# A state recurrence on VectorE with paired operations and one table of waves, and 3 idle products in place of 7

### What does this kernel compute?

```python
lam_bar = jnp.exp(lam * dt)
b_bar = ((lam_bar - 1.0) / lam)[:, :, None] * b_mat
bu = jnp.einsum('gph,blgh->blgp', b_bar, u32.astype(jnp.complex64))
a = jnp.broadcast_to(lam_bar, bu.shape)
_, states = lax.associative_scan(combine, (a, bu), axis=1)
y = jnp.real(jnp.einsum('ghp,blgp->blgh', c_mat, states)) + d_skip.astype(f32) * u32
```

### Which lines change?

VectorE works on two halves at once: `waves` holds sine, cosine and negated sine of a block side by side, so that the pairs (sine, cosine) and (cosine, negated sine) are each one operand of 2 x 272 columns, and the other operand is repeated by a zero stride. Four products become two, two sums one, and so on behind the scans. The real and the imaginary state lie in one tile. The next block's turn is issued ahead of this block's state. `fraction(i + 2)` writes in place and stands behind the first sum of iteration i. ScalarE's `sines_of` makes a third table. Its loop is as before. Ahead of the first projection `keep_warm(7, 7)` is `keep_warm(3, 7)`.

```diff
--- before.py
+++ after.py
@@ -157,12 +157,13 @@
         B0 = 3 * PC
         NT = TOK
         work = [at(ringf, B0 + i * NT, NT) for i in range(17)]
-        turns, rnd, frac = work[0:2], work[2:4], work[4:6]
-        sinT, cosT, rot = work[6:8], work[8:10], work[10:14]
+        turns, rnd = work[0:2], work[2:4]
+        waves = [at(ringf, B0 + 6 * NT, 3, NT), at(ringf, B0 + 17 * NT + 5120, 3, NT)]
+        turned = [at(ringf, B0 + (10 + 2 * j) * NT, 2, NT) for j in range(2)]
+        back = [at(ringf, B0 + 4 * NT, 2, SEQ), at(rout, 512, 2, SEQ)]
         absf, zre, zim = work[14:17]
         H0 = B0 + 17 * NT
-        xre = [at(ringf, H0 + i * SEQ, SEQ) for i in range(8)]
-        xim = [at(ringf, H0 + (8 + i) * SEQ, SEQ) for i in range(8)]
+        xstate = [at(ringf, H0 + 2 * i * SEQ, 2, SEQ) for i in range(8)]
         bre = at(ringf, H0, ST, 16)
         bim = at(ringf, H0 + 256, ST, 16)
         bb = [at(ringf, H0 + 512 + 256 * i, ST, 16) for i in range(4)]
@@ -523,9 +524,11 @@
                     act.wait_ge(s["xs5"], i - 1)
                 if i >= 1:
                     act.wait_ge(s["sines"], i)
-                link(f(absf, frac[i % 2], ACT.Abs))
-                f(sinT[i % 2], frac[i % 2], ACT.Sin, scale=-TWO_PI)
-                f(cosT[i % 2], absf, ACT.Sin, scale=-TWO_PI, bias=zero_c[:, 1:2]).then_inc(s["sines"], 1)
+                link(f(absf, rnd[i % 2], ACT.Abs))
+                sin, cos, less_sin = (waves[i % 2][:, j, :] for j in range(3))
+                f(sin, rnd[i % 2], ACT.Sin, scale=-TWO_PI)
+                f(less_sin, rnd[i % 2], ACT.Sin, scale=TWO_PI)
+                f(cos, absf, ACT.Sin, scale=-TWO_PI, bias=zero_c[:, 1:2]).then_inc(s["sines"], 1)
 
             n_proj = [0]
 
@@ -745,7 +748,7 @@
             for j in range(3):
                 last = tr(ps[4][:, j * ST:(j + 1) * ST], s5r[:, j, :], ST)
             last.then_inc(s["s5rows_turned"], 1)
-            keep_warm(7, 7)
+            keep_warm(3, 7)
             n_proj = [0]
 
             def proj_tile(n, m):
@@ -799,7 +802,7 @@
                     for j in range(4):
                         r = 32 * j
                         o = ps[6 + t // 2][r:r + 32, (t % 2) * SEQ:(t % 2 + 1) * SEQ]
-                        last = mm(o, blk[:, 2 + c, t, r:r + 32], (xre, xim)[c][(4 * t + j) % 8], c == 0, c == 1)
+                        last = mm(o, blk[:, 2 + c, t, r:r + 32], xstate[(4 * t + j) % 8][:, 1 - c, :], c == 0, c == 1)
                 last.then_inc(s["ysum"], 1)
 
             tiles = list(PROJ)
@@ -1283,9 +1286,7 @@
             def fraction(i):
 
                 dve.wait_ge(s["ph"], i + 1)
-                if i >= 2:
-                    dve.wait_ge(s["sines"], i - 1)
-                stt(frac[i % 2], rnd[i % 2], MAGIC, turns[i % 2], SU, SU).then_inc(s["rounded"], 1)
+                stt(rnd[i % 2], rnd[i % 2], MAGIC, turns[i % 2], SU, SU).then_inc(s["rounded"], 1)
 
             dve.wait_ge(s["bload"], 32)
             dve.wait_ge(s["consts"], 16)
@@ -1314,42 +1315,41 @@
             fraction(1)
 
             z = slice(META, TOK)
-            for i in range(ST):
+            twice = lambda v: v.unsqueeze(1).to_broadcast([P, 2, v.shape[1]])
+            sin_cos, cos_less = ([w[:, j:j + 2, :] for w in waves] for j in range(2))
+
+            def turn(i):
+
                 re, im = ps[2 + 2 * (i % 2)][:, 0:TOK], ps[3 + 2 * (i % 2)][:, 0:TOK]
-                sn, co = sinT[i % 2], cosT[i % 2]
                 dve.wait_ge(s["bu"], i // 2 + 1)
                 dve.wait_ge(s["sines"], i + 1)
+                tt(turned[0], twice(im), sin_cos[i % 2], MU)
+                tt(turned[1], twice(re), cos_less[i % 2], MU).then_inc(s["bu_free"], 1)
+
+            turn(0)
+            for i in range(ST):
+                dve.wait_ge(s["bu_free"], i + 1)
+                n_in = mark(tt(turned[0], turned[0], turned[1], AD))
+                if i + 2 < ST:
+                    fraction(i + 2)
+                r = s5c[:, 0, i:i + 1].to_broadcast([P, TOK])
+                after(n_in)
+                z_re = mark(V.tensor_tensor_scan(zre, r, turned[0][:, 0, :], 0.0, MU, AD))
+                z_im = mark(V.tensor_tensor_scan(zim, r, turned[0][:, 1, :], 0.0, MU, AD))
                 if i >= 1:
                     dve.wait_ge(s["xs5"], i)
-                tt(rot[0], re, co, MU)
-                n01 = mark(tt(rot[1], im, sn, MU))
-                tt(rot[2], im, co, MU)
-                tt(rot[3], re, sn, MU).then_inc(s["bu_free"], 1)
-                after(n01)
-                n_re = mark(tt(rot[0], rot[0], rot[1], AD))
-                dve.wait_ge(s["bu_free"], i + 1)
-                n_im = mark(tt(rot[2], rot[2], rot[3], SU))
-                r = s5c[:, 0, i:i + 1].to_broadcast([P, TOK])
-                after(n_re)
-                z_re = mark(V.tensor_tensor_scan(zre, r, rot[0], 0.0, MU, AD))
-                after(n_im)
-                z_im = mark(V.tensor_tensor_scan(zim, r, rot[2], 0.0, MU, AD))
                 after(z_re)
-                tt(rot[0][:, z], zre[:, z], co[:, z], MU)
-                tt(rot[1][:, z], zre[:, z], sn[:, z], MU)
+                tt(back[0], twice(zre[:, z]), sin_cos[i % 2][:, :, z], MU)
                 after(z_im)
-                n02 = mark(tt(rot[2][:, z], zim[:, z], sn[:, z], MU))
-                n13 = mark(tt(rot[3][:, z], zim[:, z], co[:, z], MU))
+                n_back = mark(tt(back[1], twice(zim[:, z]), cos_less[i % 2][:, :, z], MU))
+                if i + 1 < ST:
+                    turn(i + 1)
                 if i == 0:
                     dve.wait_ge(s["c_turned"], 1)
                 if i >= 8 and i % 4 == 0:
                     dve.wait_ge(s["ysum"], i // 4 - 1)
-                after(n02)
-                tt(xre[i % 8], rot[0][:, z], rot[2][:, z], SU)
-                after(n13)
-                tt(xim[i % 8], rot[1][:, z], rot[3][:, z], AD).then_inc(s["xs5"], 1)
-                if i + 2 < ST:
-                    fraction(i + 2)
+                after(n_back)
+                tt(xstate[i % 8], back[0], back[1], AD).then_inc(s["xs5"], 1)
 
             dve.wait_ge(s["xs5"], ST)
             chunk = ((0, META), (META, META + P), (META + P, TOK))
```

### What does the profiler show before the change?

One profiled execution on the slowest core, in us unless ns is written; L12 is line 12 of the kernel. 1 busy time (PEld: TensorE's weight loads), 2 busy tenths in 40 slices (PEclk: granted clock), 3 DMA queues, 4 the chain that ended last, 5 costly groups with the idle time before them and its releaser, 6 DMA issues.

```text
span 1166.4 us, 13722 instructions
## 1 busy us (share of the span) xinstructions
PE 1126.1 (97%) x5493; PEld 498.2 (43%) x5493; DVE 364.1 (31%) x971; ACT 179.5 (15%) x330; POOL 7.7 (1%) x19
## 2 busy tenths in 40 slices
PE   9999999999999999999999999999999999999996
PEld 7857898663333333333333333333333333333332
DVE  6989985332211111222211111111111111111112
ACT  5444733020000000010000000000000000000002
POOL 2000000000000000000000000000000000000000
PEclk9999999999999999999999999999999999999999
DMA  8565207969999999999999999999999999999995
GB/s 231 190 223 181 102 1 292 320 279 428 427 426 428 429 434 431 432 430 430 428 432 433 432 432 432 432 432 432 433 430 432 432 433 432 431 430 431 425 428 235
DMA packets 48069, 436.42 MB, mean 374 GB/s; under 512 B 17422, under 2 KB 19662, under 8 KB 31648
## 3 DMA queue, kind: packets, MB, share of 16 engines
q1 hardware_dynamic: 47328, 435.16, 89.2%
q0 software_dynamic: 448, 0.64, 0.2%
q10 hardware_dynamic: 256, 0.09, 0.0%
HBM read 434.27 MB, written 1.05 MB: 373 GB/s over the span
## 4 chain that ended last, share of the span: by engine, by line
PE 68%; DMA 27%; DVE 3%; ACT 1%; issue 1%; ACTq 0%; DVEq 0%; SPq 0%
PE ps L717 66%; DMA ring<-in_w_gate_up 17%; DMA mixed<-in_w_gate_up 6%; DMA ring<-in_w_down 3%; PE ps L720 2%; DVE mixed L1632 1%; DVE ring L1189 1%; DMA grow<-in_norm_gain 0%; DVE ring L1195 0%; DVE ring L1366 0%; ACT mixed L474 0%; DVE mixed L1195 0%; DVE ring L1192 0%; ACT ring L474 0%; ACT L474 0%
## 5 line engine op out<-in xcount | busy, mean ns | idle before, releaser
L717 PE MATMUL ps<-ring,mixed 128*64 128x512 f32 (+1 forms) x2560 | 566.0, 587 | 23.5 <-DMA ring<-in_w_gate_up 18.3
L717 PEld LDWEIGHTS ps<-ring,mixed 128*64 128x64 f32 (+1 forms) x2560 | 189.3, 139 | 377.6 <-issue 332.1
L1192 DVE TENSOR_SCALAR mixed<-ps 128x256 f32<-128x256 f32 x128 | 45.4, 418 | 660.0 <-PE ps L717 660.0
L717 PE MATMUL ps<-ring 128*128 128x256 f32 (+7 forms) x936 | 187.4, 390 | 0.0
L717 PE MATMUL ps<-mixed,cst 128*64 128x512 f32 (+2 forms) x776 | 159.8, 607 | 2.4 <-DVE cst L1503 0.8
L717 PEld LDWEIGHTS ps<-ring 128*128 128x128 f32 (+2 forms) x936 | 141.0, 183 | 43.8 <-issue 25.7
L717 PE MATMUL ps<-mixed 128*64 128x512 f32 (+2 forms) x704 | 152.5, 560 | 5.4 <-DMA mixed<-in_w_gate_up 4.9
L474 ACT ACTIVATE mixed<-mixed 128x512 f32<-128x512 f32 (+1 forms) x36 | 24.0, 676 | 502.7 <-DVE mixed L1192 502.7
L717 PEld LDWEIGHTS ps<-mixed 128*64 128x64 f32 (+1 forms) x704 | 58.4, 144 | 94.5 <-issue 80.9
L474 ACT ACTIVATE mixed<-ps 128x512 f32<-128x512 f32 (+2 forms) x89 | 50.0, 562 | 306.7 <-PE ps L717 256.1
L717 PEld LDWEIGHTS ps<-mixed,cst 128*64 128x64 f32 (+2 forms) x776 | 48.0, 151 | 105.1 <-issue 102.9
(11 more groups left out here) (152 smaller groups left out, 266.0 us busy)
## 6 DMA issues: line engine op xcount, KB each, us to landing
ring<-in_w_gate_up SPq DMA_DIRECT2D x36, 4096.0 KB, 38.7
ring<-in_w_gate_up SPq DMA_DIRECT2D x30, 2048.0 KB, 14.5
ring<-in_w_down SPq DMA_DIRECT2D x15, 4096.0 KB, 39.9
ring<-in_w_down SPq DMA_DIRECT2D x21, 2048.0 KB, 24.1
mixed<-in_w_gate_up SPq DMA_DIRECT2D x10, 4096.0 KB, 37.5
ring<-in_w_in SPq DMA_DIRECT2D x8, 2048.0 KB, 8.4
mixed<-in_w_down SPq DMA_DIRECT2D x4, 4096.0 KB, 37.1
mixed<-in_w_gate_up SPq DMA_DIRECT2D x6, 2048.0 KB, 14.1
```

The costliest lines, as they stand in the source:

```text
L717: return nc.tensor.matmul(o, l, r, start=start, stop=stop, skip_group_check=True)
L1192: return V.tensor_scalar(o, i, s1, s2, op0, op1) if op1 is not None else V.tensor_scalar(o, i, s1, None, op0)
```

### What were the times without the change?

| what | value |
|---|---|
| median of 3 runs | 1168.37 us (1168.16 to 1169.85) |
| profiled execution | 1168.22 us, span 1166.4 us |
| mean granted TensorE clock | 0.999 |
| TensorE products busy | 1126.1 us (97%) |
| VectorE busy | 364.1 us (31%) |
| ScalarE busy | 179.5 us (15%) |
| chain that ended last | PE 68%, DMA 27%, DVE 3%, ACT 1% |
| HBM read | 434.27 MB |

### What was predicted before the run?

TensorE was taken to bound the recurrence; the moved rounding's wait delays the tail. 1168.22 + 15.9 = 1184.1 us, the front's -0.65 included; forecast 1184 us, 1.4% slower, range 1176 to 1191.

### What happened to the run time?

The edit cost 1.4% of the run time.

| | before | changed |
|---|---|---|
| median | 1168.36 us (1168.16 to 1169.85, 4 runs) | 1184.89 us (1184.51 to 1187.98, 4 runs) |
| profiled execution | 1168.22, span 1166.4 | 1184.51, span 1182.7 |

The ratio is 1.0145, 95% interval [1.0126, 1.0163]: slower by 16.5 us. 1184 was forecast. Executions of the kernel before fall into a group at 1167.9 to 1168.7 us and one about 1.4 us above it, for which e3 has the traces.

A forecast was written before the change was run, and what follows sets the result against it.

The forecast's parts named there:

- The bound: In the recurrence loop TensorE, not VectorE, sets the pace; pairing cuts VectorE's work from 5.7 to 5.3 us an iteration.
- The moved wait: Rounding ahead of the scans waits some 2.1 us for ScalarE in iterations 1 to 13; cycle 7.43 us.
- The single extra delay of 2.4: Once in the loop, ScalarE must first copy a projection from TensorE, at 43.11 us, ahead of sines_of(3): +2.4 us.
- The tail: Behind the loop, chunk scans start at about 143.6 us, not 127.75: +15.9; the wait for g5 stays 1.54 us.
- The front: Ahead of the first projection, 7 idle products become 3: bounds 0 and 0.94 us, taken as -0.65.
- that leaves 0.65 us: VectorE's work at 17.30 us needs the second B matrix, landed at 16.63, so 0.65 us of 0.94 passes on.
- rival 1: Each paired VectorE operation costs two single steps: cycle +0.32 us, +4.5 over 14 iterations, 1188.6 us; chance 0.10.
- rival 4: TensorE's clock falls to 1.2 GHz as it idles in the loop: +64, 1248 us if throughout; chance 0.03.
- the ring: Loop cycle: state, ScalarE's six operations, rounding, two scans, two back-rotations, turn(i+1), next state: 7.43 us.

The follow-up runs named there:

- e3: The kernel before with only keep_warm(3, 7) in place of keep_warm(7, 7) ahead of the first projection; 1169.47 us, ratio 1.0001.
- e1: The changed kernel with the rounding, fraction(i+2), moved back behind the state of iteration i; 1169.24 us, ratio 1.0000.
- e2: The changed kernel, rounding still early, with ScalarE running turns_of(i+2) ahead of sines_of(i+1); 1169.30 us, ratio 1.0002.
- e5: The changed kernel with turn(i+1) behind the state of iteration i again, the rounding still early; 1177.72 us, ratio 1.0074.
- e6: The changed kernel without the negated sine, so ScalarE runs five operations in the cycle, not six (states wrong); 1180.73 us, ratio 1.0098.
- e4: The kernel before, unpaired, with only the rounding fraction(i+2) moved ahead of the scans; 1178.01 us, ratio 1.0074.
- e7: The changed kernel with the rounding last, and ScalarE's sigmoid and logarithm ahead of the last loop projection's copy; 1167.02 us, ratio 0.9985.
- e8: The kernel before, unpaired, with keep_warm(3, 7) and ScalarE's logarithm ahead of the last projection's copy; 1167.11 us, ratio 0.9983.

### Why was the prediction right?

- **The bound.** The loop's pace was TensorE's, so the 0.4 us an iteration that the pairs save could not show. e1 shows it: the pairs are in, and the ratio is 1.0000. The Trainium skill ("VectorE: DVE Perf Modes", Rules for kernel authors) wants the count of chained operations low. For VectorE's own time this case agrees (358.4 us against 364.1); of the kernel's time it says nothing here, with a ratio of 1.0000.
- **The moved wait.** 7.43 us a cycle forecast, 7.45 measured from state to state (95.06 to 102.51) and 7.44 from rounding to rounding; waits of 2.1, measured 2.07. Of the terms, the hop from the state to ScalarE was 0.09 in place of 0.04 (95.74 to 95.83) and the two back-rotations 1.18 in place of 1.20. The single extra delay of 2.4 measured 2.47 (from the rounding of 36.08 to that of 45.99 it is 9.91 us), and 0.35 more came at a projection of v (7.79 ahead of 76.12), which I had at zero. e1 and e2 take it away from either side, e5 and e6 change two of its terms by the amounts named.
- **The tail.** Scans at 143.6 forecast, 144.10 measured; two misses in part cancel here, which is luck: the state that releases sines_of(15) ends at 132.96, 0.7 later than forecast, and from there to the scans it is 11.1 us, 0.2 less than forecast. For g5, 160.7 was forecast and 161.14 measured. I had the wait ahead of g5 unchanged at 1.54; it was 1.06, as TensorE had lost a little more than VectorE by waiting for ScalarE's copies (1.70 at 140.41).
- **The front.** -0.65 forecast, -0.50 in the profiled run; in e3 -0.12 in the trace, and 0.3 to 0.5 us between the groups of times. The step "that leaves 0.65 us" took the landing of the B matrix from one execution; in e3 and e1 VectorE waited for it until 17.18 and 17.09, and it held most of the gain.
- **Pairing pays nothing** (rival 1) is refuted by the 715 and 681 ns. **The clock** (rival 4) did fall, to 0.50 behind the wait of 3.03 us at 95.29 and that of 2.59 at 125.06 (not behind the equal one at 65.17), but in the profiled execution the ring did not feel it. The roundings at 45.99, 53.44 and 60.88 are 7.45 and 7.44 us apart with the clock at 1.00 from 44 to 62 us, and the one behind 98.45 comes at 105.89, 7.44 later, with the clock at 0.50 ahead of it: TensorE was not in the ring. Only in two of the 13 passes (those that end at 45.99 and 76.12) did a wait of ScalarE for a projection lengthen the ring. One of the four executions of the changed kernel took 1187.98 us, 3.1 above the median, with the lowest mean clock of the four (0.993); its trace was not kept, so what the clock did there is open. In e4 TensorE was in the ring, and there the clock cost 1.7 us in a pass. The Trainium skill ("TensorE: Matmul & The Clock Gate", HAM oscillation) has idle gaps between groups of products bring the lower clock; this case agrees behind the wait of 3.03 us. The gaps of which that section speaks are longer than the waits of 1.5 us in e2 and e3, behind which the clock fell too; by the measurement, shorter ones can do it.

### What carries over to other kernels?

A statement moved up in one engine's queue is paid for by everything behind it: write down what it waits for, and then what stands ahead of that in the other engine's queue, until the ring closes; the sum of one round is the new period. If the order on the other engine can be turned round (e2), the early statement is free. And where an engine is off the bound, fewer instructions on it buy nothing; most of the 1.5 us found here came from letting a logarithm pass a copy that waited for TensorE. (e7 and e8 both have the short front as well; that move by itself was not run.)

### What did the runs show of the hardware?

- A wait of TensorE of 1.5 us ahead of the same 16 records was followed by clock 1.00 in two traces (3.69 us, kernel before and e1) and by 0.50 in two (5.38 us, e2 and e3). The times show it without a trace: 8 of 27 and 9 of 21 executions of the kernel before lie some 1.4 us above the rest, 8 of 11 of e3, and none of 11 in e7 and in e8, where the wait is 0.86 and 0.91 us.
- Longer waits did not bring it each time either: in one trace of the changed kernel the clock fell behind 3.03 us and behind one of two waits of 2.59 us; in e6 it fell behind 1.81 and 2.39 us and not behind 1.95.
- A product whose PSUM operand of 272 columns is read twice by a zero stride takes 715 ns for its 544 columns, against 717 for the sum of 544 columns from SBUF.
